# Stores moved to GpSimd's queue, row-tiled attention scores and reorderings in an fp32 encoder layer

## The diff under test

All stores of jobs are issued by GpSimd, in the period of the job, and no longer by SyncE one period later. GpSimd's program, before two loops (row squares, then sinks) for each half, is laid out by periods: in each it adds the row squares due, sets the sink of that period's piece, and issues that period's stores, each behind its wait.

The query and key tiles are split in place: both heads of a tile are rounded by one instruction of 128 partitions instead of copied crosswise by two (query) or four (key). The scores of a piece become twelve matmuls over 64 rows, the two heads in turn on rows 0 to 63 and 64 to 127, into a bank for each head, where there were eight over 128 rows; the product low x low is no longer made. The logits' order in the tile follows (head, then token block).

Reorderings: VectorE adds the first three banks of a product ahead of the period's jobs, residual adds and (as before) the weighing; two residual adds wait for later sums; ScalarE's split of weight group 3 comes between row squares; one "s" job comes a period earlier; the scaling of the first half's results comes one period later.

```diff
     step(PAIR_A, 12), step(PAIR_A, 12), step(PAIR_A, 13), step(PAIR_A, 13))
-S_AT = (36, 40, 44, 48, step(PAIR_A, 6), step(PAIR_A, 8), step(PAIR_O, 1), step(PAIR_O, 2))
+S_AT = (36, 40, 44, 48, step(PAIR_A, 5), step(PAIR_A, 8), step(PAIR_O, 1), step(PAIR_O, 2))
...
         at_attn = at[0]
-        k_hi = place("k_hi", [P, KV_HEADS, CHUNK + HS], F32R)
-        k_lo = place("k_lo", [P, KV_HEADS, CHUNK + HS], F32R)
+        k_hi = place("k_hi", [P, 2, CHUNK + HS], F32R)
+        k_lo = place("k_lo", [P, 2, CHUNK + HS], F32R)
+        at[0] = at_attn + 2 * 4 * KV_HEADS * (CHUNK + HS)
         v = place("v", [P, ST, KV_HEADS * DH])
         v_prev = place("v_prev", [P, ST, KV_HEADS * DH])
         bias = place("bias", [P, HEADS, P])
...
-            def save_split(part, slot, lo, done):
-                sp.dma_start(part[:, 0, :], slot.bitcast(F32)).then_inc(done, 16)
-                sp.dma_start(part[:, 1, :], lo).then_inc(done, 16)
-
...
             def stage_traffic(J):
-                for t, kind, i in JOBS:
-                    if t + 1 == J:
-                        save_job(kind, i)
                 for t, kind, i in JOBS:
                     if t - 1 == J:
                         load_job(kind, i)
...
-            for half in range(HALVES):
-                for kt in range(1, KT):
+            def save_split(part, slot, lo, done):
+                pool.dma_start(part[:, 0, :], slot.bitcast(F32)).then_inc(done, 16)
+                pool.dma_start(part[:, 1, :], lo).then_inc(done, 16)
+
+            def save_job(kind, i):
+
+                n = STORED[kind, i][2]
+                if kind == "x":
+                    for slot, q, lo in ((0, Q_S1, 15), (1, Q_S3, 14), (2, Q_S2, 12), (3, Q_S4, 13)):
+                        pool.wait_ge(s_lo_done, n + slot + 1)
+                        save_split(x_parts[q, i], stage[:, slot, :], mix[:, lo, :], stored[slot // 2])
+                elif kind == "m":
+                    kt, slot = M_ORDER[i], i % 2
+                    pool.wait_ge(s_lo_done, n + 1)
+                    q, of = (Q_A11, K_1) if kt in K_1 else (Q_A12, K_2)
+                    pool.dma_start(m_parts[q, of.index(kt)].rearrange("p h s -> p (h s)"),
+                                 stage[:, 2 * slot:2 * slot + 2, :].bitcast(F32).rearrange("p h s -> p (h s)")
+                                 ).then_inc(stored[slot], 16)
+                    if i < 8:
+                        pool.dma_start(mix_first[kt], mix[:, kt, :]).then_inc(stored[slot], 16)
+                elif kind == "s":
+                    m1, m2 = sum_tiles(i)[2:4]
+                    pool.wait_ge(s_lo_done, n + 1)
+                    pool.dma_start(m_parts[Q_A22, i].rearrange("p h s -> p (h s)"),
+                                 stage[:, 0:2, :].bitcast(F32).rearrange("p h s -> p (h s)")).then_inc(stored[0], 16)
+                    pool.wait_ge(s_lo_done, n + 2)
+                    save_split(m_parts[Q_S1, i], stage[:, 2, :], m2, stored[1])
+                    pool.wait_ge(s_lo_done, n + 3)
+                    save_split(m_parts[Q_S3, i], stage[:, 3, :], m1, stored[1])
+                else:
+                    a11, a12 = sum_tiles(i)[0:2]
+                    for k, q, lo in ((0, Q_S2, a11), (1, Q_S4, a12)):
+                        pool.wait_ge(s_lo_done, n + k + 1)
+                        if i in AT_ONCE:
+                            save_split(m_parts[q, i], stage_b[:, 2 * (i - 6) + k, :], lo, stored_b)
+                        else:
+                            save_split(m_parts[q, i], stage[:, k, :], lo, stored[0])
+
+            def row_squares(half, kts):
+                for kt in kts:
                     pool.wait_ge(x_sq_done, KT * half + kt + 1)
                     pool.tensor_tensor(acc[half], acc[half], x_sq[:, kt % 2, :], ALU.add
                                        ).then_inc(x_acc_done, 1)
                     pool.wait_ge(x_acc_done, (KT - 1) * half + kt)
-                if half == 0:
-                    pool.wait_ge(consts_loaded, 16 * 10)
-                for n in range(PIECES):
-                    m = PIECES * half + n
-                    if m >= 1:
-                        pool.wait_ge(exp_done, 4 * m)
-                    pool.tensor_copy(logits[:, :, P:P + 1].rearrange("p (t h) s -> p t (h s)", t=2),
-                                     sink_sb[:, 2 * (n // 2):2 * (n // 2) + 2].unsqueeze(1).broadcast_to([P, 2, 2])
-                                     ).then_inc(sink_set, 1)
+
+            def set_sink(half, n):
+                m = PIECES * half + n
+                if m >= 1:
+                    pool.wait_ge(exp_done, 4 * m)
+                pool.tensor_copy(logits[:, :, P:P + 1].rearrange("p (h t) s -> p h (t s)", t=2),
+                                 sink_sb[:, 2 * (n // 2):2 * (n // 2) + 2].unsqueeze(2).broadcast_to([P, 2, 2])
+                                 ).then_inc(sink_set, 1)
+
+            row_squares(0, range(1, KT))
+            pool.wait_ge(consts_loaded, 16 * 10)
+            for J in range(TOTAL):
+                half, g = divmod(J, GROUPS) if J < IN_GROUPS else (HALVES, -1)
+                for t, kt0 in ((22, 0), (23, 4), (25, 8), (26, 12)):
+                    if J == t:
+                        row_squares(1, range(max(kt0, 1), kt0 + 4))
+                if half < HALVES and 0 <= g - 1 - SLOT_S < PIECES:
+                    set_sink(half, g - 1 - SLOT_S)
+                for t, kind, i in JOBS:
+                    if t == J:
+                        save_job(kind, i)
...
                     sc.wait_ge(k_saved, 2)
                 sc.wait_ge(t_evac, T_TILES * half + pair + 1)
-                for a in range(2):
-                    for to in (a, 1 - a):
-                        sc.activation(k_hi[64 * to:64 * to + 64, 2 * pair + a, CHUNK:CHUNK + HS],
-                                      k_stage[pair][64 * a:64 * a + 64, 0:HS], ACT.Copy).then_inc(k_hi_done, 1)
+                sc.activation(k_hi[:, pair, CHUNK:CHUNK + HS], k_stage[pair][:, 0:HS], ACT.Copy).then_inc(k_hi_done, 1)
 
             def q_tile_hi(half, i):
...
                     sc.wait_ge(s_ready, 2 * n)
-                for a in range(2):
-                    rows = slice(64 * a, 64 * a + 64)
-                    sc.activation(q_stack[rows, a, :], q_t[rows, 0:HS], ACT.Copy).then_inc(q_hi_done, 1)
+                sc.activation(q_stack[:, 0, :], q_t[:, 0:HS], ACT.Copy).then_inc(q_hi_done, 1)
 
...
-                if 3 <= J + 1 < TOTAL:
+                if 4 <= J + 1 < TOTAL:
                     split_hi(J + 1)
...
                 if J == 1:
                     for kt in range(KT - SQUARES_LAG, KT):
                         x_square(0, kt)
+                        if kt == KT - 4:
+                            split_hi(3)
...
                 if j == 2 * Q_S2 + 1:
                     copy_u(p, range(ST - 1))
-                if J == step(PAIR_O + 1, 11):
+                if J == step(PAIR_O + 1, 12):
                     finish_first()
...
                     ve.wait_ge(u_copied, ST * (p + 1))
                     ve.wait_ge(y_added, added(p, Q_S1, ST - 1))
                 elif k == 1:
-                    ve.wait_ge(y22_added, 8 * p + ST)
+                    ve.wait_ge(y22_added, 8 * p + 2 * ST - 1)
+                elif p < PAIRS - 1:
+                    ve.wait_ge(y_added, added(p, Q_A22, ST - 2))
                 else:
                     ve.wait_ge(y_added, added(p, Q_S3, ST - 1))
                 y = (y12, y22, y21)[k][p]
...
                 for c in range(2):
                     rows = slice(64 * c, 64 * c + 64)
-                    last = ve.scalar_tensor_tensor(
-                        out=logits[rows, :, 0:P],
-                        in0=n_banks[rows, 0:2, :].rearrange("p t (a s) -> p (t a) s", a=2)[:, :, 64 * c:64 * c + P],
-                        scalar=DH ** -0.5,
-                        in1=bias[rows, 2 * i:2 * i + 2, :].rearrange("p a s -> p (a s)").unsqueeze(1).broadcast_to([64, 2, 2 * P]),
-                        op0=ALU.mult, op1=ALU.add)
+                    for a in range(2):
+                        last = ve.scalar_tensor_tensor(
+                            out=logits[rows, 2 * a:2 * a + 2, 0:P],
+                            in0=S_bank[a][rows, :].rearrange("p (t s) -> p t s", t=2)[:, :, 64 * c:64 * c + P],
+                            scalar=DH ** -0.5, in1=bias[rows, 2 * i + a, :].unsqueeze(1).broadcast_to([64, 2, P]),
+                            op0=ALU.mult, op1=ALU.add)
                 last.then_inc(scaled, 1)
                 ve.wait_ge(scaled, m + 1)
                 if half == 0 and tp == 0:
 
-                    settle(ve.memset(logits[0:64, 0:2, 0:64], -1e30))
+                    settle(ve.memset(logits[0:64, 0:4:2, 0:64], -1e30))
                 ve.wait_ge(sink_set, m + 1)
                 settle(ve.tensor_reduce(row_max[:], logits, AX.X, ALU.max))
                 ve.tensor_scalar(minus_max[:], row_max[:], -1.0, None, ALU.mult).then_inc(shifted, 1)
 
```

(47 more changed lines are left out.)

## The program it belongs to

```python
h = _rmsnorm(x, norm_g[l])
proj = jnp.einsum('bsd,de->bse', h, w_in[l])                 # 2048 -> 5120
ua, va, ga, q, k, v, gb, xc, gc = jnp.split(proj, pts, axis=-1)
ya = _spatial_gating(ua, va, a_ln_g[l], a_ln_b[l], a_w_s[l], a_b_s[l])
yb = _swa_sink_attention(q, k, v, b_sinks[l], rel_bias)      # 16 heads of 64, 4 kv heads
yc = _multiscale_pool(xc, c_w_pool[l], c_scale[l])
mix = jnp.concatenate([ya * jax.nn.silu(ga), yb * jax.nn.silu(gb), yc * jax.nn.silu(gc)], axis=-1)
x = x + jnp.einsum('bse,ed->bsd', mix, w_out[l])
return _rmsnorm(x, final_g)                                  # after the layer
# in _swa_sink_attention, for 64 queries against the 128 keys that end with them:
logits = jnp.einsum('bcqkgd,bcjkd->bckgqj', qb, kb) * (1.0 / math.sqrt(64)) + bias
m = jnp.maximum(jnp.max(logits, axis=-1, keepdims=True), sink)
p = jnp.exp(logits - m); p = p / (jnp.sum(p, axis=-1, keepdims=True) + jnp.exp(sink - m))
```

## Where the time went without the edit

| | before |
|---|---|
| time, median of three runs (lowest, highest) | 1275.7 us (1270.99, 1276.23) |
| profiled execution: time, span | 1271.56 us, 1269.7 us |
| TensorE busy | 1234.1 us, 97% |
| VectorE, ScalarE, GpSimd busy | 843.7, 519.1, 52.6 us (66%, 41%, 4%) |
| granted TensorE clock, mean | 0.991 |
| DMA queue of SyncE | 313.12 MB, 68.6% of 16 engines' span |
| stores x_parts<-stage, x_parts<-mix | 32 each, 256.0 KB each, 2.9 and 3.0 us to landing |
| stores m_parts<-stage | 24, 512.0 KB each, 7.4 us to landing |

### Profiler output for the unedited kernel

One profiled execution on the slowest core, in us unless ns is written; L12 is line 12 of the kernel. 1 busy time (PEld: TensorE's weight loads), 2 busy tenths in 40 slices (PEclk: granted clock), 3 DMA queues, 4 the chain that ended last, 5 costly groups with the idle time before them and its releaser, 6 DMA issues.

```text
span 1269.7 us, 16115 instructions
## 1 busy us (share of the span) xinstructions
PE 1234.1 (97%) x6182; PEld 1022.3 (81%) x6182; DVE 843.7 (66%) x1079; ACT 519.1 (41%) x915; POOL 52.6 (4%) x70
## 2 busy tenths in 40 slices
PE   7999999999999999999999999999889999999996
PEld 6888888888987888888888888788777888788885
DVE  7568676754587677866457677865767665565565
ACT  7455454546454355554343122232332422324135
POOL 3400000003300000000000000000000000000000
PEclk9999999999999999999999999999989999999998
DMA  8489445554563346666886886669997799855769
GB/s 308 125 307 325 161 172 180 171 179 140 200 226 139 131 153 219 218 226 228 349 281 255 310 317 240 199 229 362 376 338 276 273 360 384 313 188 188 289 216 345
DMA packets 98814, 314.15 MB, mean 247 GB/s; under 512 B 10129, under 2 KB 13233, under 8 KB 87345
## 3 DMA queue, kind: packets, MB, share of 16 engines
q1 hardware_dynamic: 98736, 313.12, 68.6%
HBM read 241.77 MB, written 71.30 MB: 247 GB/s over the span
## 4 chain that ended last, share of the span: by engine, by line
PE 80%; DMA 7%; DVE 5%; ACT 3%; issue 2%; POOL 1%; SPq 1%; ACTq 0%; DVEq 0%; POOLq 0%
PE n_bank L1568 14%; PE n_bank L1570 14%; PE n_bank L1569 14%; PE t_bank L1568 9%; PE t_bank L1569 9%; PE t_bank L1570 9%; PE n_bank L1762 2%; DMA raw<-w_dram 2%; PE n_bank L1789 2%; DMA residual<-x_dram 2%; PE n_bank L1773 1%; DMA mix<-x_t_dram 1%; DVE w_lo L1108 1%; PE e_bank L1568 1%; PE e_bank L1569 1%
## 5 line engine op out<-in xcount | busy, mean ns | idle before, releaser
L1108 DVE TENSOR_TENSOR w_lo<-raw,w_hi 128x1024 fp32r<-128x1024 f32 (+1 forms) x116 | 136.9, 1218 | 149.2 <-ACT w_hi L811 148.7
L1568 PE MATMUL t_bank<-op_hi,w_hi 128*128 128x512 f32 x512 | 201.5, 393 | 0.0
L1569 PE MATMUL t_bank<-op_lo,w_hi 128*128 128x512 f32 x512 | 200.6, 392 | 0.0
L1570 PE MATMUL t_bank<-op_hi,w_lo 128*128 128x512 f32 x512 | 200.2, 391 | 0.0
L1568 PE MATMUL n_bank<-w_hi,s_ring 128*128 128x512 f32 x448 | 175.9, 393 | 9.2 <-DVE t L1187 8.0
L1568 PE MATMUL n_bank<-s_ring,w_hi 128*128 128x512 f32 x448 | 178.9, 399 | 4.1 <-DVE t L1187 4.1
L811 ACT ACTIVATE w_hi<-raw 128x1024 fp32r<-128x1024 f32 (+1 forms) x116 | 113.3, 1021 | 157.6 <-PE t_bank L1570 112.7
L1569 PE MATMUL n_bank<-w_lo,s_ring 128*128 128x512 f32 x448 | 175.3, 391 | 0.0
L1570 PE MATMUL n_bank<-w_hi,s_ring 128*128 128x512 f32 x448 | 175.3, 391 | 0.0
L1570 PE MATMUL n_bank<-s_ring,w_lo 128*128 128x512 f32 x448 | 174.9, 390 | 0.0
L1569 PE MATMUL n_bank<-s_ring,w_hi 128*128 128x512 f32 x448 | 174.8, 390 | 0.0
(11 more groups left out here) (225 smaller groups left out, 1885.9 us busy)
## 6 DMA issues: line engine op xcount, KB each, us to landing
s_ring<-x_parts SPq DMA_DIRECT2D x112, 512.0 KB, 5.9
s_ring<-m_parts SPq DMA_DIRECT2D x112, 512.0 KB, 5.7
raw<-w_dram SPq DMA_DIRECT2D x46, 1024.0 KB, 5.1
y_w<-w_b_dram SPq DMA_DIRECT2D x16, 1024.0 KB, 11.2
mix<-x_t_dram SPq DMA_DIRECT2D x56, 256.0 KB, 5.2
m_parts<-stage SPq DMA_DIRECT2D x24, 512.0 KB, 7.4
x_parts<-stage SPq DMA_DIRECT2D x32, 256.0 KB, 2.9
x_parts<-mix SPq DMA_DIRECT2D x32, 256.0 KB, 3.0
```

The costliest lines, as they stand in the source:

```text
L1108: ve.tensor_tensor(w_lo[:, J % 2, part], w_source(J)[:, part], w_hi[:, J % 2, part].bitcast(F32), ALU.subtract).then_inc(lo_done, 1)
L1568: pe.matmul(psum_out, stat[0], mov[0], start=first, stop=False)
L1569: pe.matmul(psum_out, stat[0], mov[1], start=False, stop=False)
L1570: return pe.matmul(psum_out, stat[1], mov[0], start=False, stop=last)
```

## A guess before measuring

TensorE, busy 97% of the span, was taken to bound the kernel. Bank waits -8, clock -3, queries -3, scores -2, stores +2 sum to -14 us: 1262 us, range 1246 to 1284.

## Timing with the edit

Change in run time: -1.5%.

The changed kernel took 1255.59 us (median; 1254.0 to 1255.73) where the kernel before took 1274.67 us: 0.9852 of it, 95% interval 0.9828 to 0.9875, 19 us less. The profiled execution has a span of 1252.2 us, 17.5 us less than before.

A forecast was written before the change was run, and what follows sets the result against it.

The forecast's parts named there:

- Bank waits and clock: TensorE's waits for VectorE's adds, 12.1 us: adds put ahead remove 8 us, and 3 of 5 us lost clock return.
- The queries' wait: TensorE's 2.3 us wait after the queries' split: fewer VectorE key instructions remove it, about 3 us with the clock.
- The scores: Attention score matmuls: twelve side by side cost six slots instead of eight, 2 us gained over 32 pieces.
- The stores: Job stores issued by GpSimd: same bytes, but building them before setting the next sink is charged 2 us.
- The strongest other way: Row halves not side by side, 15 us, and late sinks, 5 us, give 1282 us; slower was given 0.20.

## Review

### Why the prediction was right, and where its terms were off

The forecast was 1262 us (1246 to 1284), faster. The kernel took 1255.59 us in place of 1274.67, so the direction and the main cause held, and the gain, 19 us, was larger than the 14 us forecast.

**The main cause: where work stands in the program order of VectorE and ScalarE.** TensorE may refill a bank once VectorE's add has read it, and it needs the next weights, which ScalarE and VectorE split. Before, those adds stood behind jobs, and the jobs behind stores, so 12.1 us of bank waits fell on TensorE. The longest of them, in the timelines of ScalarE, VectorE and TensorE in the kernel before: a job's rounding waits for stores, VectorE's subtraction for the rounding, the add (L1187) comes after both, and TensorE waits for it:

```profile
884.02 0.63 ACT L885 ACTIVATE stage<-c 128x512 fp32r<-128x512 f32 x1 [11.25 <-DMA m_parts<-c]
884.75 0.69 DVE L1129 TENSOR_TENSOR stage<-c,stage 128x512 fp32r<-128x512 f32 x1 [5.85 <-ACT stage L885]
...
896.08 2.47 DVE L1187 TENSOR_TENSOR t<-n_bank,t 128x512 f32<-128x512 f32 x4
896.82 0.80 PE L1568 MATMUL n_bank<-s_ring,w_hi 128*128 128x512 f32 x1 [3.86 <-DVE t L1187]
```

With three moves alone made in the kernel before (adds ahead of jobs and residual adds, one job a period earlier, one scaling a period later) it took 1254.58 us, 0.986 of the time before, against 0.985 for the whole change. With everything changed except the order of the adds it took 1267.18 us. With the adds moved alone it took 1261.72 us: that is 11 of the 19 us. The rest needs the two other moves, because ScalarE's split of the weights, and VectorE's work behind it, then stand behind a job that waits 11.6 us for the stores of the job ahead of it, and later behind a scaling that waits 8.5 us for VectorE.

**Bank waits and clock: right step, but it took more than the adds.** For putting the adds ahead the forecast took 8 of 12.1 us of bank waits and 3 of 5 us of lost clock, 11 in all, and that is what the adds alone gained: 11 us, with one bank wait of 3.6 us left and a new wait of 3.5 us for weights. The whole change gained more. Its matmuls came 18.6 us earlier between 871 us and the last one (5.7 + 8.9 + 2.6 + 1.4 by their starts), and the profile before had as much to give: 12.1 us waited for banks, 1.2 us for weights in one wait, and 0.06 x 30 + 0.05 x 70 = 5.3 us of clock, 18.6 us. When the waits went, the granted clock stayed at 1.00 in these stretches, so the clock came back in full. The earlier job and the later scaling, to which the forecast gave no price, made that difference: with them the kernel took 1254.58 us, without them 1261.72, some 7 us. The last 2 us did not reach the end: from the last matmul to the end it takes 12.6 us instead of 10.5. Every kernel with the later scaling takes 11.9 to 12.6 us there, and the one with the adds alone 8.6, so of the 5.4 us that the last product gains beside that one, 4.0 are given back. That the scaled results' stores, now nearer the end, are what lengthens the tail was not tried by itself.

**The queries' wait: right.** Forecast 3 us, gained 3.9 us by the starts of the matmuls around it: the wait of 2.3 us is gone and the clock, 0.94 over 30 us there before, is 1.00. With scores, queries and keys put back together the wait of 2.3 us is there again, and the 3.9 us are lost.

**The scores: wrong sign.** The forecast gained 2 us: six slots of two matmuls side by side in place of eight, less something for changing the array's shape. The first part is so: in the trace two matmuls of 64 rows share each 0.11 us, and the scores take 0.84 us instead of 0.95. The mis-sized term is the change of shape, twice a piece: the scores begin 0.18 us later behind the transposes, the projection behind them 0.09 us later, and its second matmul another 0.09 us. A piece costs 0.15 us more, 32 pieces just under 5 us. That the change of shape is the reason follows from where the delays stand, at the two changes and nowhere else; no run changes the shape alone. With scores, queries and keys put back the kernel took 1254.42 us, 0.986 of the time before, where the whole change gave 0.985: the loss of 5 us and the 3.9 us of the queries' wait nearly cancel. The Trainium skill, "TensorEngine Tiling (Array Packing)", section "Key Properties", says that different tiles can load weights and multiply in parallel and that changing the tiling mode drains the engine; the trace agrees with the first by the shared 0.11 us slot, and the 0.18 us late start fits the second.

**The stores: their charge of 2 us did not show in the time.** With the stores back in SyncE's queue, a period later, the kernel took 1253.95 us, 0.9854 of the time before, the same as with them on GpSimd (1255.59 us, 0.9852). What the forecast feared is in the trace, but small: once, after eight stores in a row, GpSimd set the next sink late, VectorE's maximum waited for it, and TensorE for the probabilities. The timelines of GpSimd and VectorE in the changed kernel:

```profile
106.48 0.69 POOL L699 DMA_DIRECT2D x_parts<-stage  x1 [15.68 <-DVE mix L1136]
...
109.82 0.54 POOL L699 DMA_DIRECT2D x_parts<-stage  x1
114.26 0.55 POOL L700 DMA_DIRECT2D x_parts<-mix  x1 [3.90 <-issue]
114.80 0.20 POOL L747 COPY probs<-sink_sb 128x4 f32<-128x4 f32 x1
...
115.11 0.69 DVE L1312 TENSOR_REDUCE row_max<-probs 128x4 f32<-128x516 f32 x1 [2.31 <-POOL probs L747]
```

VectorE waited 2.3 us here and TensorE 0.6 us behind it; TensorE's other wait for probabilities, 0.6 us at 92 us, comes before GpSimd's first store. Nor did leaving earlier gain anything beside the moves: early stores shorten the 11.3 us wait of one job to 7.2 us, which is enough for TensorE, but the moved job is enough too. With the stores early and that job in its old place the kernel took 1256.13 us.

**The strongest other way** that the forecast named, to 1282 us, had two conditions: that the row halves run in turn (15 us), and that late sinks cost TensorE 5 us. The first did not hold; the second cost 0.6 us.

**Luck in the sum.** It came within 6.4 us of the measured time in part because two errors of some 7 us each went opposite ways: the two further moves gained 7 us and were given nothing, and the scores lost just under 5 us where 2 were to be gained.

### What to carry to other kernels

When a busy engine waits on another for short work (an add that frees a bank, a split that readies weights), look at what stands ahead of that work in the other engine's program: moving the short work ahead gave 11 us here, and with two more moves of one period each 18 us, without touching the work itself. Count the clock that falls after such a wait with the wait, where the profile shows that it fell: 5.3 us beside 13.3 us here, and it came back in full. A move that looks like the change's main part (a new queue for 48 MB of stores) can be worth nothing when another part removes the same wait; putting each back alone tells, and so does making the rest alone.

### What had not been expected of the hardware

Changing from matmuls over 128 rows to two row halves and back cost about 0.35 us of late starts a piece (0.18 us before the scores, 0.09 us after the last score, 0.09 us at the projection), more than the 0.20 us by which the scores themselves got shorter, from the first one's start to the last one's (0.84 us before, 0.64 us after).

GpSimd issues a store in 0.54 us, but twelve times in the run one stood for 1.1 to 4.2 us with nothing in its program to wait for; the 3.9 us above are one of them. In the trace each of these twelve began 0.35 to 0.40 us after one of GpSimd's own stores, one to four issues earlier, had landed. So it looks as if GpSimd waits for room among its stores that have not landed; no run tries that by itself.
